# SSM parameter loads and Toeplitz copies dealt out over other DMA queues in a two-layer hybrid decoder step

### Which function is being tuned?

```python
def s5_layer(u, h_re0, h_im0, P, i):
    ...
    dt = jnp.exp(P['s5_log_dt'][i].astype(f32))[:, None]
    mag = jnp.exp(dt * a_re)
    ab_re = mag * jnp.cos(dt * a_im)
    ab_im = mag * jnp.sin(dt * a_im)
    ...
    bb_re = f_re[..., None] * b_re - f_im[..., None] * b_im
    bb_im = f_re[..., None] * b_im + f_im[..., None] * b_re
    bu_re = jnp.einsum('btgc,gpc->btgp', ug, bb_re)
    bu_im = jnp.einsum('btgc,gpc->btgp', ug, bb_im)
    ...
    _, _, h_re, h_im = lax.associative_scan(combine, (A_re, A_im, bu_re, bu_im), axis=1)
    y = (jnp.einsum('btgp,gcp->btgc', h_re, P['s5_c_re'][i]) - jnp.einsum('btgp,gcp->btgc', h_im, P['s5_c_im'][i])
         + P['s5_d'][i].reshape(S5_GROUPS, S5_GROUP) * ug).reshape(B, T, S5_WIDTH)
```

### Which lines change?

The three loads for the rows and all eight of C go out on ScalarE's queue and count on one semaphore, for which VectorE's and ScalarE's row work and TensorE's transposes of C now wait. The two loads of B go out on GpSimd's queue behind the small vectors, and only the product with B waits for them. The last three of the eight shifted copies go out on GpSimd's queue, ahead of the router's loads; SyncE's keeps five. The consumers of the copies wait for both queues.

```diff
-            pe.wait_ge(ev("s5_in"), 16 * (len(s5_loads) - 7))
-            pe.wait_ge(ev("h0_in"), 96)
+            pe.wait_ge(ev("s5_ab"), 16 * len(s5_rows + s5_c))
...
+            pe.wait_ge(ev("s5_side"), 32)
             b = V.claim()
             for j in range(2):
                 ins = pe.transpose(b[:, P * j:P * j + P], H0R[:, j, :], ident)
...
-            pe.wait_ge(ev("k_ready"), 16 * CL)
+            pe.wait_ge(ev("k_ready"), 16 * (CL - 3))
+            pe.wait_ge(ev("s5_side"), 32 + 48)
...
-            dve.wait_ge(ev("s5_ab"), 16 * 3)
+            dve.wait_ge(ev("s5_ab"), 16 * len(s5_rows + s5_c))
...
-            dve.wait_ge(ev("s5_in"), 16 * (len(s5_loads) - 7))
+            dve.wait_ge(ev("s5_in"), 16 * len(s5_b))
             fb = [bc(SV[:, 2 + j, :], [P, GP, SC_N], 2) for j in range(2)]
             cmul(BB[:, 0], BB[:, 1], BRAW[:, 0], BRAW[:, 1], *fb)
...
-            for i, (dst, src) in enumerate(s5_loads[:-4]):
-                act.dma_start(dst, src).then_inc(ev("s5_ab" if i < 3 else "s5_in"), 16)
+            for dst, src in s5_rows:
+                act.dma_start(dst, src).then_inc(ev("s5_ab"), 16)
+            for dst, src in s5_c:
+                act.dma_start(dst, src).then_inc(ev("s5_ab"), 16)
...
-            act.wait_ge(ev("s5_ab"), 16 * 3)
+            act.wait_ge(ev("s5_ab"), 16 * len(s5_rows + s5_c))
...
+        def k_block(engine, t, name):
+            engine.dma_start(KT_[SC_N * t:SC_N * t + SC_N, :, SC_N * t:P], KL[0:SC_N, :, 0:P - SC_N * t]).then_inc(ev(name), 16)
...
             for dst, src in vec_loads:
                 pool.dma_start(dst, src).then_inc(ev("vec_in"), 16)
-            for dst, src in s5_loads[-4:]:
-                pool.dma_start(dst, src).then_inc(ev("h0_in"), 16)
+            for dst, src in s5_b:
+                pool.dma_start(dst, src).then_inc(ev("s5_in"), 16)
...
             s.mark(pool.memset(KT_, 0.0), ev("k_zero"))
+            pool.wait_ge(ev("k_zero"), 1)
+            pool.wait_ge(*mark["kl"])
+            for t in range(CL - 3, CL):
+                k_block(pool, t, "s5_side")
             for dst, src in router_loads:
                 pool.dma_start(dst, src).then_inc(ev("router_in"), 16)
...
-            for t in range(CL):
-                sp.dma_start(KT_[SC_N * t:SC_N * t + SC_N, :, SC_N * t:P], KL[0:SC_N, :, 0:P - SC_N * t]).then_inc(ev("k_ready"), 16)
+            for t in range(CL - 3):
+                k_block(sp, t, "k_ready")
```

More of the change, by code:

```diff
@@ L394, in program @@
         vec_loads = [(VROW[VOFF[n]:VOFF[n] + w, :], rows_of(n)) for n, w in VECS]
-        s5_loads = [
+        s5_rows = [
             (A_RE, a["s5_a_re"][0].rearrange("(g two) s -> g (two s)", two=2)),
@@ L399, in program @@
         ]
+        s5_b, s5_c = [], []
         for j, n in enumerate(("s5_b_re", "s5_b_im")):
-            s5_loads.append((BRAW[:, j], a[n][0].rearrange("(g two) s c -> (two s) g c", two=2)))
+            s5_b.append((BRAW[:, j], a[n][0].rearrange("(g two) s c -> (two s) g c", two=2)))
         for j, n in enumerate(("s5_c_re", "s5_c_im")):
@@ L404, in program @@
                 for two in range(2):
-                    s5_loads.append((CN[:, j, t, two * SP_N:(two + 1) * SP_N],
-                                     a[n][0].rearrange("(t g two) c s -> t two g c s", t=2, two=2)[t, two]))
+                    s5_c.append((CN[:, j, t, two * SP_N:(two + 1) * SP_N],
+                                 a[n][0].rearrange("(t g two) c s -> t two g c s", t=2, two=2)[t, two]))
         router_loads = []
@@ L2778, in _ @@
             mark["rets_scaled"] = (act_step, s.n[act_step.name])
-            act.wait_ge(ev("k_ready"), 16 * CL)
+            act.wait_ge(ev("k_ready"), 16 * (CL - 3))
+            act.wait_ge(ev("s5_side"), 32 + 48)
             for q in range(8):
@@ L2865, in _ @@
             for j, n in enumerate(("state_s5_re", "state_s5_im")):
-                pool.dma_start(H0R[:, j, :], a[n][0].rearrange("b (g two) s -> (b g) (two s)", two=2)).then_inc(ev("h0_in"), 16)
+                pool.dma_start(H0R[:, j, :], a[n][0].rearrange("b (g two) s -> (b g) (two s)", two=2)).then_inc(ev("s5_side"), 16)
             for dst, src in vec_loads:
                 pool.dma_start(dst, src).then_inc(ev("vec_in"), 16)
-            for dst, src in s5_loads[-4:]:
-                pool.dma_start(dst, src).then_inc(ev("h0_in"), 16)
+            for dst, src in s5_b:
+                pool.dma_start(dst, src).then_inc(ev("s5_in"), 16)
             s.do(pool.memset(RWF[:, 2 * KD * 20:], 0.0))
```

### What did one profiled run look like?

One profiled execution on the slowest core, in us unless ns is written; L12 is line 12 of the kernel. 1 busy time (PEld: TensorE's weight loads), 2 busy tenths in 40 slices (PEclk: granted clock), 3 DMA queues, 4 the chain that ended last, 5 costly groups with the idle time before them and its releaser, 6 DMA issues.

```text
span 903.4 us, 20960 instructions
## 1 busy us (share of the span) xinstructions
PE 851.2 (94%) x8756; PEld 612.6 (68%) x8756; DVE 439.0 (49%) x946; ACT 241.5 (27%) x520; POOL 165.4 (18%) x217
## 2 busy tenths in 40 slices
PE   8999999999999999999979889999999999899996
PEld 6788777777556566777865576668766776556654
DVE  3599954746224326244941634523544373233436
ACT  1135222124111113245434323230660052111113
POOL 5106033001400001000028942002700005000000
PEclk8999989999999999999999999985899999999999
DMA  9873801245999998432000050002726467999911
GB/s 241 281 211 64 193 12 52 69 182 205 410 414 419 415 389 209 140 112 81 0 12 11 16 154 13 4 1 75 219 71 234 135 240 267 418 415 419 415 50 49
DMA packets 79836, 165.27 MB, mean 183 GB/s; under 512 B 19809, under 2 KB 58136, under 8 KB 70850
## 3 DMA queue, kind: packets, MB, share of 16 engines
q1 hardware_dynamic: 68348, 149.43, 46.2%
q0 software_dynamic: 6624, 14.06, 5.4%
q10 hardware_dynamic: 4768, 0.41, 0.5%
HBM read 155.70 MB, written 6.99 MB: 180 GB/s over the span
## 4 chain that ended last, share of the span: by engine, by line
PE 72%; DVE 13%; DMA 6%; ACT 4%; issue 2%; ACTq 2%; SPq 1%; DVEq 0%
PE bank L2147 11%; PE bank L1711 11%; PE bank L2014 7%; PE bank L2194 6%; PE bank L2182 6%; DMA scratch<-in_moe_w_up 3%; DVE scratch L2269 3%; PE bank L835 3%; PE bank L1673 2%; DMA scratch<-in_s_c_re 2%; ACTq L2724 2%; PE bank L942 2%; PE bank L685 2%; SPq L2966 1%; PE bank L2136 1%
## 5 line engine op out<-in xcount | busy, mean ns | idle before, releaser
L2728 ACT ACTIVATE scratch<-bank 128x280 f32<-128x280 f32 (+6 forms) x125 | 57.7, 473 | 394.3 <-PE bank L2182 101.7
L1711 PE MATMUL bank<-x_fm,weight_slots 128*128 128x280 f32 x576 | 140.0, 404 | 1.7 <-ACT scratch L2728 0.8
L1711 PEld LDWEIGHTS bank<-x_fm,weight_slots 128*128 128x128 f32 x576 | 109.5, 192 | 30.1 <-ACT x_fm L2826 1.8
L2147 PE MATMUL bank<-weight_slots,scratch 128*64 128x256 f32 x672 | 93.7, 380 | 1.1 <-DMA weight_slots<-in_moe_w_gate 0.6
L2269 DVE TENSOR_TENSOR scratch<-bank,scratch 128x256 f32<-128x256 f32 x16 | 6.8, 424 | 156.5 <-PE bank L2147 156.5
L2147 PEld LDWEIGHTS bank<-weight_slots,scratch 128*64 128x64 f32 x672 | 59.7, 137 | 24.7 <-issue 4.7
L2194 PE MATMUL bank<-scratch 128*128 128x280 f32 x256 | 66.6, 406 | 0.0
L2014 PE MATMUL bank<-scratch,weight_slots 128*128 128x280 f32 x256 | 62.6, 402 | 0.0
L1673 PE MATMUL bank<-warm 128*128 128x256 f32 x196 | 56.3, 421 | 4.2 <-ACTq L1402 2.4
L2147 PE MATMUL bank<-scratch 128*64 128x256 f32 x352 | 57.0, 379 | 3.4 <-DMA scratch<-in_moe_w_up 3.4
L2269 DVE TENSOR_TENSOR scratch<-scratch 128x128 f32<-128x128 f32 (+13 forms) x74 | 50.8, 698 | 18.5 <-ACT scratch L2728 16.4
(11 more groups left out here) (452 smaller groups left out, 1276.7 us busy)
## 6 DMA issues: line engine op xcount, KB each, us to landing
weight_slots<-in_moe_w_down SPq DMA_DIRECT2D x24, 1024.0 KB, 13.8
weight_slots<-in_moe_w_up SPq DMA_DIRECT2D x22, 1024.0 KB, 12.2
weight_slots<-in_moe_w_gate SPq DMA_DIRECT2D x20, 1024.0 KB, 15.1
scratch<-in_moe_w_gate SPq DMA_DIRECT2D x12, 1024.0 KB, 11.2
scratch<-in_moe_w_up SPq DMA_DIRECT2D x10, 1024.0 KB, 12.8
weight_slots<-in_od_w_in SPq DMA_DIRECT2D x9, 1024.0 KB, 5.9
weight_slots<-in_ev_w_in SPq DMA_DIRECT2D x8, 1024.0 KB, 12.6
scratch<-in_moe_w_down SPq DMA_DIRECT2D x8, 1024.0 KB, 16.1
```

The lines of the kernel that those rows point to most:

```text
L1711: ins = pe.matmul(b[:, 0:NT], w[:, k, P * m2:P * m2 + P], src[:, k, :], start=(k == 0), stop=(k == kt - 1))
L2147: ins = pe.matmul(b[CAP * j:CAP * j + CAP, 0:DE], XG[:, q % 2, k, CAP * j:CAP * j + CAP], w[j][:, k, :], start=(k == 0), stop=(k == KD - 1))
L2728: return act.activation(dst, b[:rows, 0:width], f, **kw).then_inc(ring.free, 1)
```

### What were the times without the change?

| | before |
|---|---|
| time, three runs | 915.04, 913.57, 902.18 us |
| profiled execution, its time and its span | 905.1 us, 903.4 us |
| TensorE busy | 851.2 us (94%) |
| VectorE, ScalarE, GpSimd busy | 439.0, 241.5, 165.4 us |
| mean granted TensorE clock | 0.965 of full speed |
| HBM traffic | 180 GB/s over the span |

### What was predicted before the run?

Only waits shown by nearly always busy TensorE or VectorE, in the first 125 us, were taken as winnable. Gains of 1.3 and 0.7 us made -2 us: likeliest near 910 us, range 899 to 917 us.

### Faster or slower?

Run time went up by 2.4%.

The changed kernel is slower: 923.64 us (median of 10 runs, 916.76 to 933.16) against 904.28 us for the kernel before (10 runs, 897.51 to 920.12); ratio 1.0236, 95% interval 1.0184 to 1.0287, so that a loss of just under 2% is not excluded. The profiled execution's span went from 903.4 to 920.5 us, its mean granted TensorE clock from 0.965 to 0.953.

The account below looks back on a forecast made before the run.

Parts of the forecast that it names:

- The loads in a new order win about 1.3 us of waiting for C: Start of the kernel: with C ahead of B, TensorE's 1.29 us wait before C's transposes goes and later work moves up.
- the forecast's whole gain: First 125 us: 1.3 us from the wait for C plus 0.7 us from the Toeplitz copies, 2.0 us.
- B lands before VectorE multiplies it: Start of the kernel: B, issued later on GpSimd's queue, still lands before VectorE multiplies it; no time was put on it.
- The state's issue moves from 89.8 to about 100.6 us: GpSimd's queue: the state's load stands behind router loads that wait for the Toeplitz kernel (88.9 us) and take 11 us.
- It then takes about 6 us: State's load, 1 MB at the constants' rate: lands at 106.6 us, scaled by 108.6, before ScalarE's Toeplitz banks at 109.9.
- strongest way to a slower kernel: State's load takes 11.5 us, ScalarE is free at 114.1 us, 4.2 us late: a 2.2 us loss, about 916 us.
- Two queues make the wait for the copies go: Before TensorE's 106.25 us products: the 1.35 us wait goes, but VectorE's scan then limits, so 0.7 us is counted.
- Later stages only shift: Work after the changed first 125 us of the 903 us span: moves in time only, with no gain or loss added.

### Why was the prediction wrong?

Main cause: the retention state's load landed too late. The change puts three Toeplitz copies, the 14 router loads and, behind them, the state's load after GpSimd's wait for the Toeplitz kernel. The state then landed at 121.4 us; ScalarE, which scales it before it empties the Toeplitz banks, stood 18.14 us, and TensorE 9.09 us behind ScalarE. From the start of its last projection block to its first work behind the Toeplitz products TensorE took 38.3 us (95.14 to 133.41) instead of 23.8 us (97.19 to 120.99). Of these 14.5 us more, 9.1 are the wait for ScalarE, 2.3 a longer wait for the copies (3.62 instead of 1.35), and 3.0 come from products that ran slower behind the two waits (5.36 instead of 3.69 us, 3.31 instead of 1.94), at granted clocks of 0.58 and 0.54.

With the state's load alone moved ahead of GpSimd's wait the same stretch took 28.3 us, and the kernel went from 1.0236 to 1.0057 of the time before (1.0013 to 1.0100). With GpSimd's copies moved behind the router loads and the state it took 24.4 us, and the ratio was 0.9987 (0.9941 to 1.0034).

The prediction, step by step:

- *The loads in a new order win about 1.3 us of waiting for C.* Right, and undersized. C was there before the row arithmetic was through, as forecast: its last load let ScalarE start at 17.62 us, and TensorE's transposes of C began at 27.86 us, after 1.85 us of waiting for the row arithmetic, instead of at 31.59 us. This holds in all profiled executions: 31.18 to 31.59 us in the three with the old order, each time after a wait for C (1.29, 2.96 and 3.25 us), 27.81 to 28.29 us in the four with the new order, without one. In the kernel after, the 3.7 us shrank to 2.0 at once, because the 16 products that follow took 5.63 us instead of 3.94, at a granted clock of 0.70. It is luck that the forecast's whole gain was 2.0 us as well: its other part, the copies, won nothing. With the new order alone the kernel took 897.42 us against 905.02, ratio 0.9941 (0.9897 to 0.9985).
- *B lands before VectorE multiplies it.* Right: that product starts at 42.06 us with no wait.
- *The state's issue moves from 89.8 to about 100.6 us.* Right: 100.29 us.
- *It then takes about 6 us, by the rate of the constants on the same queue, or at worst the 11.5 us it took before, so ScalarE has it just in time.* This step failed: it took 21.1 us. Both rates come from stretches in which the state or the constants had nothing slow ahead of them in their queue. Here the router's loads, which took 3.0 us each when GpSimd issued them before the copies, ran beside the copies and took 14.3 us, and the state stood behind them: GpSimd's queue moved 0.15 MB from 100 to 111 us and 1.05 MB from 111 to 122 us. Issued ahead of all that, the same load took 5.0 us. With the same wait ahead of the router loads but every copy on SyncE's queue it took 13.6 us, in one execution, which points to the three copies in its own queue for much of the rest. The prediction did name a late state as its strongest way to a slower kernel, but priced it at 4.2 us of delay; the path was right and the size was not.
- *Two queues make the wait for the copies go.* This failed too: 1.35 us became 3.62 us. From the first issue to TensorE's start on the copies it was 17.4 us before (88.89 to 106.25) and 19.6 us after (86.84 to 106.48). With three copies still on GpSimd's queue, but behind the router loads, it was 17.9 us (85.14 to 103.08): with the router loads out of the way the split saves nothing. With GpSimd waiting for the Toeplitz kernel and every copy on SyncE's queue it was 25.2 us (89.97 to 115.17), with a wait of 9.19 us, so router loads beside the copies cost time without any split, and beside them the split is the quicker way for the copies. The Trainium skill (DMA: Bandwidth & Descriptors, "Issuing engines are not separate DMA queues") says that all issuing engines share the same 16 DMA engines, and that using several only saves the time to issue. The 17.4 and 17.9 us agree with this. The gap between 25.2 and 19.6 us need not contradict it: SyncE took 16.0 us to issue eight copies there and 9.8 us to issue five, and no run separates the issuing from the rest.
- *Later stages only shift.* Not quite. In the profiled executions TensorE is 12.4 us behind after the Toeplitz products (133.41 against 120.99), 6.8 us in the first mixture of experts, and 17.1 us at the end. Some 5 us came back where the kernel before ran at a granted clock of 0.88 and the one after at 1.00, that is without the stretches at 1.2 GHz. Some 7 us were lost again in the odd layer, at 0.83 against 0.88. This share's cause is open. With the copies alone the profiled execution had a like stall, 16.6 us behind after the Toeplitz products, and ended only 7.1 us behind (spans of 910.5 and 903.4 us), so the stall by itself does not bring the loss in the odd layer. Over all executions the mean clock was 0.949 after and 0.964 before, 0.963 with the state's load first, and 0.962 with the copies alone.

The forecast stood on three runs of the kernel before with a median of 913.57 us; ten put it at 904.28. The change of -2 us that was forecast came out at +19.4 us.

The parts alone, 0.9941 for the loads and 1.0192 for the copies, multiply to 1.013, not 1.0236. The interval of the copies alone (1.0123 to 1.0261) leaves room for much of the rest; whether the granted clock of the odd layer makes up what is left is not shown.

### What carries over to other kernels?

When work is put in front of other work in a queue, price everything behind it, down to the engine that waits for the last of it: here three small copies and a wait moved a load that they have nothing to do with, and an in-order engine that needs that load also empties the banks TensorE waits for. Do not take a transfer's time from another stretch: ask what stands ahead of it in its queue and what the other queues move at that moment. Issue loads that need nothing early, ahead of a wait. Do not count on a second queue to speed up copies: here it saved nothing without other loads beside them (17.9 us against 17.4), and with such loads it sped up the copies and held up what stood behind them. Read a wait in more than one execution before it is priced: the wait for C was 1.29, 2.96 and 3.25 us in three executions with the same loads at the start.

### What did the runs show of the hardware?

Loads of the router's fine weights (16 KB each), alone on the engines, landed in 3.0 us; beside the copies and the weights in 9.8 to 14.6 us, three to five times as long. The state's load, 1 MB on GpSimd's queue, took from 5.0 to 21.1 us (5.0, 10.2, 11.4, 11.5, 13.6, 20.5, 21.1), by what stood ahead of it and beside it.

The same copies make fewer packets on GpSimd's queue. With the new order of the loads, all eight copies on SyncE's queue made 5264 packets there and 816 on GpSimd's from 75 to 135 us; with three of them (192 KB) on GpSimd's queue and the state first it was 3680 and 928. So the three made 1584 packets on one queue and 112 on the other, yet the copies as a whole were not quicker for it (17.4 and 17.9 us).

In the kernel after TensorE sat idle for 3.62 us ahead of its first Toeplitz products; these took 5.36 us instead of 3.69, at a granted clock of 0.58 from 107 to 111 us, and after the 9.09 us wait it began the next group at 0.54 (121 to 128 us), near the 1.2 GHz level. The other runs agree: the same 32 products took 3.69 us behind waits of 1.28, 1.35 and 1.94 us, and 5.21 to 5.84 us behind waits of 3.47, 4.15 and 9.19 us.

The windows view of the kernel after, 107 to 111 and 121 to 128 us:

```profile
107.00:111.00 4.00, 4.00 (x23) 3.73 (x22) 3.69 (x10) 0.00 (x0) 0.00 (x0) 0.58 1.24 157
...
121.00:128.00 7.00, 3.46 (x20) 3.08 (x22) 0.00 (x0) 3.92 (x5) 0.00 (x0) 0.54 0.00 0
```
